# Feed-forward norm weights applied per partition behind the transposes, in one fp32 encoder layer

## Chip, core and metric

The kernel runs on one core of a Trainium2 chip. The metric is the device time of one launch, in microseconds. The engines are TensorE (PE; its weight loads are shown apart as PEld), VectorE (DVE), ScalarE (ACT), GpSimd (POOL) and SyncE (SP, which issues most DMAs). Each has its own instruction stream, and they meet at semaphores only.

## What is computed

One layer for 1024 prompt tokens and 8 x 16 sample tokens, D_MODEL 1024, D_FF 2816, all fp32. Cut to what matters:

```python
xn = rms_norm(x, norm_mix_w)
h, gb, gc, q, k, v, g_conv, g_attn = split(xn @ w_in)
q, k = rms_norm(q per head), rms_norm(k per head)
y_conv = gb * causal_conv3(gc * h)
y_attn = sliding-window attention with sinks (window 128, chunks of 64)
x = x + (sigmoid(g_conv) * y_conv + sigmoid(g_attn) * y_attn) @ w_out
xn = rms_norm(x, norm_ffn_w)        # x / rms(x) * norm_ffn_w, one weight per feature
y = x + (silu(xn @ w_gate) * (xn @ w_up)) @ w_down
```

## The kernel before

The 1152 tokens are 9 tiles of 128 rows. TensorE multiplies in fp32r with a split: each operand is kept as a rounded part (hi) and a rest (lo), and each product is three matmuls (`PASSES`). ACT makes the hi part by a copy, DVE or POOL the lo part by a subtraction.

The order of the work is written out by hand for each engine, and the stages are these.

1. First norm and values (0 to 49 us). For each tile ACT squares the row and takes the root (`norm_stats`), DVE scales the row by 1/rms and by the weight row (`norm_scale`, L1084), PE transposes the 8 blocks (`norm_transpose`), ACT writes the hi part of the transposed activations (`norm_hi_part`), DVE the lo part (`norm_lo_part`), and PE multiplies with the value columns in two halves of the features (`v_unit`). The first half needs the split weight slab 0, the second one slab 1; both are split by ACT (`split_hi`, L721) and POOL (`split_lo`, L508). PE transposes tiles 0 and 1 before the first product, and on ACT the statistics of tile 1 stand before the hi part of tile 0. DVE waits for the weight row before anything else (L1095).
2. Keys and queries with their head norms (49 to 188 us): PE feature products (L1504), per head sums on PE (`head_sums`), square root on ACT, reciprocal on DVE.
3. Attention laid between the feature products of the other projections (188 to 538 us). For each of 16 steps and 3 parts of a step, PE makes scores (`s1`), ACT the exponentials (`exps`), DVE the denominators, PE transposes the probabilities (`s2`) and multiplies with the values (`s3`). `s1` of a part waits until the exponentials of the part before have read the scores. In the first part the last `head_sums` stands in the middle of the feature product (hook 2, that is, before the third of its 8 groups of matmuls), and ACT splits a weight slab (L873) before the first exponentials.
4. Remaining projections (538 to 812 us) and the output projection (812 to 919 us).
5. The feed-forward part (919 us to the end), in two passes over the tokens (tiles 0 to 3, then 4 to 8) and 11 chunks of the hidden features. The gate and up projections use a fast matrix scheme with 7 products in place of 8: activations are cut in 2 x 2 blocks (features by tokens: B11, B12, B21, B22), and from them come T1 = B12 - B11, T2 = B22 - T1, T4 = B21 - T2, T3 = B22 - B12. The blocks stand transposed in PSUM, [128 features, 4 feature tiles, tokens]. `mix_copies` (ACT, L954) copies B11, B22 and B21 to SBUF, and `mix` (DVE, L1332) makes the four differences, in the order T1, T2, T4, T3. `mix_hi` (ACT) and `mix_lo` (DVE, POOL) split the seven blocks. There are five mixes: mix(0) and mix(1) for the first pass, with 128-token blocks; mix(2) for the sample tile, with 64-token blocks, in chunk 3; mix(3) and mix(4) for the second pass, between the passes.

Around mix(0) and mix(1) the streams are these. PE does the last 18 row units of the output projection (L1729, `LAST_ROWS`), with `mix_transposes(0)` after unit 9 and `mix_transposes(1)` after unit 12. `mix_transposes(1)` waits until mix(0) has been read. Row unit n waits until DVE has added unit n-4 to X (`last_add`, L1356). DVE does the additions, and between them mix(0) after addition 8, the weight sums of the next unit (`weight_sums(1)`, four instructions) after addition 10, and mix(1) after addition 12; addition 13 stands behind mix(1). ACT does the copies of mix(0), then scales tiles 2 and 3 (`norm_scale_act`, L983), then the hi parts. POOL multiplies tiles 2 and 3 by the weight row (L691) and then makes lo parts.

The weight row of the feed-forward norm is a [128, 1024] tile that SP loads by a broadcast DMA (L440). In mix(2), which stands inside a pair of projections, DVE's next instruction is the fourth block sum of the pair (L1399), for which PE's sixth product waits. In the border between the passes, DVE goes through h_lo, weight sums, mix(3), `norm_scale` of tile 7, four row additions, two lo parts, mix(4), lo parts and additions, and weight sums again.

Of the kernel before, what the change touches and what calls it, by code (L numbers as in the profile page):

```python
# [160 lines left out]
def build(nc, io):  # L161
    ctx = ExitStack()
    with ctx:
# [72 lines left out]
        cwT = sb("cwT", [P, 3, KT])  # L236
        qnw = sb("qnw", [P, 1])
# [13 lines left out]
        rows_st, rows_cw = A[:, 1, 4 * P:5 * P], A[0:24, 1, 5 * P:6 * P]  # L251
# [122 lines left out]
        def _(sp):  # L374
# [65 lines left out]
            sp.dma_start(wbc_f[:, :], io["norm_ffn_w"][0].partition_broadcast(P)).then_inc(wbc_in, 16)  # L440
# [47 lines left out]
        def _(gp):  # L488
# [35 lines left out]
            gp.dma_start(rows_cw, io["conv_w"][0].rearrange("w (j c) -> (w j) c", c=P)).then_inc(const_in, 16)  # L524
            for s in range(2):
                gp.dma_start(qnw[HD * s:HD * (s + 1), :], io["q_norm_w"].rearrange("a d -> d a")).then_inc(const_in, 16)
                gp.dma_start(knw[HD * s:HD * (s + 1), :], io["k_norm_w"].rearrange("a d -> d a")).then_inc(const_in, 16)
# [99 lines left out]
            for i in range(2):  # L627
                for j in range(4):
                    slab = Slab(Q_SLAB + j + 1, 4, i)
                    gp.wait_ge(w_hi, slab.n + 1)  # L630
                    for g in range(NG):
# [7 lines left out]
                        if (i, j, g) == (1, 2, 2):  # L639
# [3 lines left out]
                            gp.wait_ge(const_in, 16 * 15)  # L643
# [43 lines left out]
            for t in (2, 3):  # L687
                gp.wait_ge(d_free, LAST_BASE + LAST_POS[1, t] + 1)
                for h in range(4):
                    part = slice(h * 2 * P, (h + 1) * 2 * P)  # L690
                    ins = gp.tensor_tensor(xw_f[t - 2][:, 4 * h:4 * h + 4, :],  # L691
                                           X[:, t, part].rearrange("p (k c) -> p k c", k=4),
                                           wbc_f[:, part].rearrange("p (k c) -> p k c", k=4), ALU.mult)
                ins.then_inc(xw_pool, 1)
# [20 lines left out]
        def _(act):  # L715
# [40 lines left out]
            norm_stats(0, 1)  # L756
# [6 lines left out]
            for t in range(NT):  # L763
                norm_hi_part(t)
                if t + 2 < NT:
                    norm_stats(0, t + 2)
                if t == 0:
                    split_hi(Slab(1))
# [45 lines left out]


# [250 lines left out]
        def _(dve):  # L1066
# [5 lines left out]
            def norm_scale(ph, t):  # L1072

                xn, wbc = ((xn_p, wbc_p), (xn_f, wbc_f))[ph]
# [9 lines left out]
                dve.scalar_tensor_tensor(out=xn[:, pos % 2, :], in0=X[:, t, :], scalar=rms[:, t:t + 1], in1=wbc[:, :],  # L1084
# [18 lines left out]
            dve.wait_ge(const_in, 16 * 15)  # L1103
            def head_scale(bank, w, out, weight=None):
# [11 lines left out]
            dve.wait_ge(smallT, 2)  # L1116
# [132 lines left out]
            dve.wait_ge(small_done, 2)  # L1249
# [79 lines left out]
            def mix(i):  # L1329

                def step(x, a, b):
                    dve.tensor_tensor(mix_cols(xc_f, i, x), a, b, ALU.subtract).then_inc(xc_T, 1)  # L1332

                dve.wait_ge(xc_copy, 3 * i + COPY_POS[B11])
                step(T1, mix_block(i, "B12"), mix_cols(xc_f, i, B11))
                dve.wait_ge(xc_copy, 3 * i + COPY_POS[B21 if i == 2 else B22])
                dve.wait_ge(xc_T, 4 * i + T_POS[T1])
                step(T2, mix_block(i, "B22"), mix_cols(xc_f, i, T1))
                dve.wait_ge(xc_copy, 3 * i + COPY_POS[B21])
                dve.wait_ge(xc_T, 4 * i + T_POS[T2])  # L1340
                step(T4, mix_block(i, "B21"), mix_cols(xc_f, i, T2))
# [579 lines left out]
```

## Time and profile before

| | us |
|---|---|
| median of 3 runs (lowest, highest) | 1702.14 (1701.66, 1703.0) |
| the profiled execution's own time | 1702.15 |
| its span | 1700.4 |
| PE busy | 1673.7 |
| DVE busy | 959.4 |
| POOL busy | 886.6 |
| ACT busy | 694.9 |

The span is the time from the first to the last instruction in the trace; the launch adds some 1.8 us around it. PE is busy 98% of it. The granted TensorE clock of the whole execution was 0.998. A span this full means that only PE's own work and its few waits count: what any other engine does costs nothing until PE waits for it.

### The profile page before, as it was taken

To read this page: it belongs to the slowest core of one execution; us is meant where nothing else is said; L and a number is where in the kernel's file an instruction comes from. 1 tells how busy PE (TensorE), PEld (TensorE's weight loads), DVE (VectorE), ACT (ScalarE), POOL (GpSimd) and SP (SyncE) were. 2 spreads that over 40 slices of the span, in tenths; PEclk is the share of its full clock that TensorE was granted. 3 is DMA by queue.
4 is the path that set the end of the run, shared out by engine and by line. 5 is a ranking of instruction groups with operands and counts; after the bars stand their busy time and mean duration, and the time that the engine had idled before them with its cause. 6 is when DMAs were issued, how large, how long until landed. Compare 5 with 4: busy or idle time off the path is not lost.

```text
span 1700.4 us, 27837 instructions
## 1 busy us (share of the span) xinstructions
PE 1673.7 (98%) x10510; PEld 1567.6 (92%) x10510; DVE 959.4 (56%) x1520; ACT 694.9 (41%) x1567; POOL 886.6 (52%) x808
## 2 busy tenths in 40 slices
PE   7999999999999999999999999999999999999999
PEld 7999888899889999999888899999989999999998
DVE  5466665636563412322568666757777555655555
ACT  6333566636665111111116444454454333333331
POOL 3544443333431212121239887887889656666662
PEclk9999999999999999999999999999999999999999
DMA  5211111111110111114121333233233222222222
GB/s 176 47 38 37 47 33 35 41 30 46 33 32 26 50 38 38 50 37 161 39 87 38 100 99 112 88 101 112 100 118 106 92 83 74 76 86 80 83 87 74
DMA packets 136057, 120.29 MB, mean 71 GB/s; under 512 B 24195, under 2 KB 117663, under 8 KB 135937
## 3 DMA queue, kind: packets, MB, share of 16 engines
q1 hardware_dynamic: 130400, 115.89, 21.7%
q10 hardware_dynamic: 4896, 2.36, 0.5%
q8 instruction: 76, 1.25, 0.3%
q0 software_dynamic: 640, 0.43, 0.1%
q14 instruction: 45, 0.36, 0.1%
HBM read 113.33 MB, written 5.32 MB: 70 GB/s over the span
## 4 chain that ended last, share of the span: by engine, by line
PE 94%; DVE 3%; issue 1%; ACT 1%; DMA 0%; SPq 0%; POOL 0%; DVEq 0%; ACTq 0%
PE banks L1504 37%; PE banks L1790 28%; PE banks L1851 15%; PE banks L1729 5%; PE banks L1667 2%; PE banks L1649 2%; PE banks L1527 1%; PE banks L1629 1%; PE banks L1540 1%; PE banks L1638 0%; DMA X<-in_x_prompt 0%; DVE w_sums L1327 0%; DVE xc_full L1332 0%; DVE w_sums L1324 0%; PE banks L1672 0%
## 5 line engine op out<-in xcount | busy, mean ns | idle before, releaser
L1504 PE MATMUL banks<-x_hi,w_hi 128*128 128x384 f32 x1200 | 410.7, 342 | 0.0
L1504 PE MATMUL banks<-x_hi,w_lo 128*128 128x384 f32 x1200 | 401.7, 335 | 0.0
L1504 PE MATMUL banks<-x_lo,w_hi 128*128 128x384 f32 x1200 | 401.6, 335 | 0.0
L1790 PE MATMUL banks<-xc_hi,ring_a 128*128 128x256 f32 (+1 forms) x1200 | 249.2, 298 | 3.9 <-DVE u L1399 3.9
L1504 PEld LDWEIGHTS banks<-x_hi,w_hi 128*128 128x128 f32 x1200 | 225.4, 188 | 4.4
L1504 PEld LDWEIGHTS banks<-x_lo,w_hi 128*128 128x128 f32 x1200 | 225.6, 188 | 0.0
L1504 PEld LDWEIGHTS banks<-x_hi,w_lo 128*128 128x128 f32 x1200 | 225.3, 188 | 0.0
L508 POOL TENSOR_TENSOR w_lo<-w_raw,w_hi 128x1024 fp32r<-128x1024 f32 x31 | 81.6, 2631 | 272.6 <-ACT w_hi L721 272.6
L1790 PEld LDWEIGHTS banks<-xc_hi,ring_a 128*128 128x128 f32 x1200 | 197.8, 191 | 4.5 <-DVE u L1399 4.1
L675 POOL TENSOR_TENSOR ring_a<-raw_f,ring_a 128x512 fp32r<-128x512 f32 x133 | 190.1, 1441 | 21.2 <-ACT ring_a L949 20.2
L516 POOL TENSOR_TENSOR w_lo<-w_raw,w_hi 128x256 fp32r<-128x256 f32 x84 | 60.7, 756 | 228.2 <-ACT w_hi L721 228.2
L1790 PE MATMUL banks<-xc_lo,ring_a 128*128 128x256 f32 (+1 forms) x600 | 178.3, 297 | 0.0
L1437 DVE TENSOR_TENSOR X<-banks,X 128x512 f32<-128x512 f32 x190 | 123.3, 684 | 36.6 <-PE banks L1851 36.6
L1790 PE MATMUL banks<-xc_hi,ring_o 128*128 128x256 f32 (+1 forms) x640 | 134.7, 296 | 0.0
L1851 PE MATMUL banks<-ring_a,h_act 128*128 128x512 f32 x570 | 132.5, 390 | 0.0
L1851 PEld LDWEIGHTS banks<-ring_a,h_act 128*128 128x128 f32 x570 | 106.1, 188 | 22.6 <-DVE X L1437 1.2
L675 POOL TENSOR_TENSOR ring_a<-w_sums,ring_a 128x512 fp32r<-128x512 f32 x63 | 88.1, 1398 | 74.4 <-ACT ring_a L949 74.4
L721 ACT ACTIVATE w_hi<-w_raw 128x1024 fp32r<-128x1024 f32 x60 | 63.5, 1058 | 151.8 <-PE banks L1504 89.8
L1790 PEld LDWEIGHTS banks<-xc_lo,ring_a 128*128 128x128 f32 x600 | 114.6, 191 | 0.4
L949 ACT ACTIVATE ring_a<-raw_f 128x512 fp32r<-128x512 f32 x133 | 81.8, 625 | 78.1 <-PE banks L1851 54.2
L1790 PEld LDWEIGHTS banks<-xc_hi,ring_o 128*128 128x128 f32 x640 | 105.7, 190 | 0.2
L1107 DVE RECIPROCAL branch<-branch 128x384 f32<-128x384 f32 x30 | 76.6, 2552 | 48.7 <-ACT branch L791 48.7
(229 smaller groups left out, 3414.3 us busy)
## 6 DMA issues: line engine op xcount, KB each, us to landing
w_raw<-in_w_in SPq DMA_DIRECT2D x104, 256.0 KB, 3.1
raw_f<-in_w_gate SPq DMA_DIRECT2D x88, 256.0 KB, 3.0
raw_f<-in_w_up SPq DMA_DIRECT2D x88, 256.0 KB, 3.2
raw_f<-in_w_down SPq DMA_DIRECT2D x88, 256.0 KB, 2.8
X<-in_x_prompt SPq DMA_DIRECT2D x16, 512.0 KB, 8.9
w_raw<-in_w_out SPq DMA_DIRECT2D x16, 256.0 KB, 3.0
out_y_prompt<-X SPq DMA_DIRECT2D x16, 256.0 KB, 2.0
X<-in_x_sample SPq DMA_DIRECT2D x2, 512.0 KB, 12.0
```

The source lines that it names most:

```text
L508: gp.tensor_tensor(ws[slab.slot][1][:, :], raw[slab.slot][:, :], ws[slab.slot][0][:, :].bitcast(F32), ALU.subtract).then_inc(w_lo, 1)
L516: ins = gp.tensor_tensor(ws[slab.slot][1][:, part], raw[slab.slot][:, part], ws[slab.slot][0][:, part].bitcast(F32), ALU.subtract)
L675: gp.tensor_tensor(slot_view(n, 1), slot_source(n), slot_view(n, 0).bitcast(F32), ALU.subtract).then_inc(f_lo, 1)
L721: act.activation(ws[slab.slot][0][:, :], raw[slab.slot][:, :], ACT.Copy).then_inc(w_hi, 1)
L949: act.activation(slot_view(n, 0), slot_source(n), ACT.Copy).then_inc(f_hi, 1)
L1107: dve.reciprocal(kr[:, bank[0], :], kr[:, bank[0], :]).then_inc(h_rs, 1)
L1437: dve.tensor_tensor(x, banks[:, row_bank(n), :], x, ALU.add).then_inc(y_free, 1)
L1504: mm = pe.matmul(banks[:, bank, 0:G], ws[slot][w][:, kt * P:(kt + 1) * P], xs[x][:, kt, g * G:(g + 1) * G], start=(kt == 0 and n == 0), st ...
L1649: mm = pe.transpose(banks[:, 5 + k, h * P:(h + 1) * P], Pb[:, (3 * t + u) % 2, h, k * P:(k + 1) * P], ident[:, :])
L1729: mm = pe.matmul(banks[:, bank, :], acts[act_slot][:, k, x, t * P:(t + 1) * P], ws[slot][w][:, k * 512:(k + 1) * 512], start=(k == 0 and n ...
L1790: mm = pe.matmul(banks[:, bank, 0:nb], ring(n)[:, w, k * P:(k + 1) * P], xc[x][:, X_OF_PROD[j], k, 0:nb], start=(start and k == 0 and z == 0),
L1851: mm = pe.matmul(banks[:, row_bank(n), :], rows, ring(SLOT0[r] + 2 * hf + k)[:, w, :], start=(k == 0 and o == 0), stop=(k == 1 and o == 2))
```

## The change

The weight of the feed-forward norm is held as `ffn_w` and `minus_ffn_w`, [128, 8], one value per partition and feature tile, loaded as 8 rows by POOL, transposed on PE with the other small tables and copied out twice by DVE. The broadcast row, DVE's wait for it and POOL's multiplications are gone. Rows are scaled by 1/rms alone. The weights come in where the transposed blocks are read from PSUM: a copy becomes four activations with a per-partition scale, a difference becomes four `scalar_tensor_tensor` with a per-partition scalar. Two edits concern the order: tile 0 is finished first in stage 1, and the exponential table, the head sums and the first exponentials come ahead in stage 3.

```diff
+        ffn_w = sb("ffn_w", [P, KT])
+        minus_ffn_w = sb("minus_ffn_w", [P, KT])
@@ SP
             sp.wait_ge(m_lo, 4)
-            sp.dma_start(wbc_f[:, :], io["norm_ffn_w"][0].partition_broadcast(P)).then_inc(wbc_in, 16)
@@ POOL
+            gp.dma_start(rows_fw, io["norm_ffn_w"][0].rearrange("(j c) -> j c", c=P)).then_inc(const_in, 16)
-            for t in (2, 3):
-                gp.wait_ge(d_free, LAST_BASE + LAST_POS[1, t] + 1)
-                for h in range(4):
-                    part = slice(h * 2 * P, (h + 1) * 2 * P)
-                    ins = gp.tensor_tensor(xw_f[t - 2][:, 4 * h:4 * h + 4, :],
-                                           X[:, t, part].rearrange("p (k c) -> p k c", k=4),
-                                           wbc_f[:, part].rearrange("p (k c) -> p k c", k=4), ALU.mult)
-                ins.then_inc(xw_pool, 1)
@@ ACT, stage 1
             split_hi(Slab(0))
-            norm_stats(0, 1)
             for t in range(NT):
                 norm_hi_part(t)
+                if t == 0:
+                    norm_stats(0, 1)
+                    split_hi(Slab(1))
                 if t + 2 < NT:
                     norm_stats(0, t + 2)
-                if t == 0:
-                    split_hi(Slab(1))
@@ ACT, stage 3
+            act.activation(spare[:, 0:1], eps[:, :], ACT.Exp)
-                    split_hi(Slab(PAIR_SLAB + t + 1, 10, i), "f", PAIR_FEAT + 10 * i + t - 1)
+                    if (i, t) != (0, 0):
+                        split_hi(Slab(PAIR_SLAB + t + 1, 10, i), "f", PAIR_FEAT + 10 * i + t - 1)
                     for u in range(3):
                         exps(i, t, u)
+                        if (i, t, u) == (0, 0, 0):
+                            split_hi(Slab(PAIR_SLAB + 1), "f", PAIR_FEAT - 1)
@@ ACT, mix_copies and norm_scale_act
-                    act.activation(mix_cols(xc_f, i, x), mix_block(i, name), ACT.Copy).then_inc(xc_copy, 1)
+                    row = 4 if name in ("B21", "B22") else 0
+                    for k in range(4):
+                        ins = act.activation(mix_cols(xc_f, i, x)[:, k, :], mix_block(i, name)[:, k, :], ACT.Copy,
+                                             scale=ffn_w[:, row + k:row + k + 1])
+                    ins.then_inc(xc_copy, 1)
-                act.wait_ge(xw_pool, t - 1)
-                act.activation(xn_f[:, t % 2, :].rearrange("p (k c) -> p k c", c=HD), xw_f[t - 2], ACT.Copy,
-                               scale=rms[:, t:t + 1]).then_inc(xn_act, 1)
+                act.activation(xn_f[:, t % 2, :], X[:, t, :], ACT.Copy, scale=rms[:, t:t + 1]).then_inc(xn_act, 1)
@@ DVE, norm_scale and the first tiles
+                if ph == 1:
+                    dve.tensor_scalar(xn_f[:, pos % 2, :], X[:, t, :], rms[:, t:t + 1], None, ALU.mult).then_inc(xn_ready, 1)
+                    return
+                if q == 0:
+                    dve.wait_ge(wbc_in, 16)
-            dve.wait_ge(wbc_in, 16)
             norm_scale(0, 0)
-            norm_scale(0, 1)
             for t in range(NT):
                 norm_lo_part(t)
+                if t == 0:
+                    norm_scale(0, 1)
                 if t + 2 < NT:
                     norm_scale(0, t + 2)
+            dve.tensor_copy(ffn_w[:, :], banks[:, 7, P + 24:P + 32]).then_inc(small_done, 1)
+            dve.tensor_scalar(minus_ffn_w[:, :], banks[:, 7, P + 24:P + 32], -1.0, None, ALU.mult).then_inc(small_done, 1)
@@ DVE, mix
-                def step(x, a, b):
-                    dve.tensor_tensor(mix_cols(xc_f, i, x), a, b, ALU.subtract).then_inc(xc_T, 1)
+                def step(x, name, weight, other, op):
+                    for k in range(4):
+                        ins = dve.scalar_tensor_tensor(out=mix_cols(xc_f, i, x)[:, k, :], in0=mix_block(i, name)[:, k, :],
+                                                       scalar=weight[:, k:k + 1], in1=mix_cols(xc_f, i, other)[:, k, :],
+                                                       op0=ALU.mult, op1=op)
+                    ins.then_inc(xc_T, 1)
-                step(T3, mix_cols(xc_f, i, B22), mix_block(i, "B12"))
+                step(T3, "B12", minus_upper, B22, ALU.add)
@@ PE
             norm_transpose(0)
-            norm_transpose(1)
             for t in range(NT):
                 mm = v_unit(t, 0)
                 if t < NT - V_LATE:
                     if t == 0:
+                        norm_transpose(1)
                         pe.wait_ge(w_lo, 2)
+            pe.transpose(banks[:, 7, P + 24:P + 32], rows_fw, ident[0:KT, 0:KT]).then_inc(smallT, 1)
-                            hooks[2] = lambda: head_sums(1, 3 * PAIR_FEAT - 1)
+                            hooks[1] = lambda: head_sums(1, 3 * PAIR_FEAT - 1)
```

## Rows read from the trace of the kernel before

**Rows 1.** Page, part 1: busy time, share and instructions of TensorE.

```profile
PE 1673.7 (98%) x10510; PEld 1567.6 (92%) x10510; DVE 959.4 (56%) x1520; ACT 694.9 (41%) x1567; POOL 886.6 (52%) x808
```

**Rows 2.** Waits of TensorE's matmuls: line, releaser, us in total, times, longest.

```profile
PE banks L1517 <- DVE xn_p L1084: 10.8, 2, 8.3
PE banks L1790 <- DVE u L1399: 4.1, 2, 3.9
PE banks L1729 <- DVE X L1356: 2.5, 1, 2.5
PE banks L1619 <- ACT soft L843: 1.7, 1, 1.7
PE banks L1790 <- DVE gate L1390: 1.5, 1, 1.5
```

**Rows 3.** Timeline, the first 20 us: start, duration, engine, line, idle before.

```profile
8.26 1.94 PE L1517 MATMUL banks<-ident,xn_p 128*128 128x128 f32 x8 [8.26 <-DVE xn_p L1084]
9.30 2.35 POOL L508 TENSOR_TENSOR w_lo<-w_raw,w_hi 128x1024 fp32r<-128x1024 f32 x1 [6.67 <-ACT w_hi L721]
9.47 1.06 ACT L732 ACTIVATE scratch_p<-X 128x1024 f32<-128x1024 f32 x1 [0.26 <-DMA X<-in_x_prompt]
...
13.63 1.04 ACT L721 ACTIVATE w_hi<-w_raw 128x1024 fp32r<-128x1024 f32 x1
...
14.41 0.56 PE L1527 MATMUL banks<-w_hi,x_hi 128*128 128x256 f32 x1
...
17.68 0.58 PE L1527 MATMUL banks<-w_hi,x_hi 128*128 128x256 f32 x1 [0.37 <-POOL w_lo L508]
...
19.03 0.28 PE L1527 MATMUL banks<-w_hi,x_hi 128*128 128x256 f32 x1
```

**Rows 4.** Timeline around the first exponentials.

```profile
190.23 0.51 PE L1540 MATMUL banks<-sq_split,blockones 128*128 128x384 f32 x2
...
192.32 1.28 ACT L840 ACT_TABLE_LOAD   x1
...
195.70 0.40 PE L1619 MATMUL banks<-mask,halves 64*128 64x256 bf16 x4 [1.69 <-ACT soft L843]
```

**Rows 5.** Chain that ended last, 902 to 930 us: start, us, what.

```profile
902.50 0.61 ACT xc_full L954
...
906.01 1.20 DVE X L1356 x2
...
907.84 1.66 DVE w_sums L1324
...
913.54 5.78 PE banks L1729 x18
```

**Rows 6.** Groups of instructions by form: count, busy us, mean ns.

```profile
L954 ACT ACTIVATE xc_full<-banks 128x512 f32<-128x512 f32 x12 | 6.2, 592 | 0.3 <-PE banks L1769 0.3
L847 ACT ACTIVATE probs<-probs,soft 128x256 f32<-128x256 f32 x144 | 62.9, 500 | 72.7 <-DVE soft L1168 72.7
L1134 DVE TENSOR_SCALAR cache_kT<-banks,qnw 128x128 f32<-128x128 f32 x16 | 5.5, 342 | 0.0
```

**Rows 7.** Timeline: four activations with [64, 128] outputs, back to back.

```profile
205.08 1.11 ACT L830 ACTIVATE O<-banks 64x128 f32<-64x128 f32 x4
```

**Rows 8.** Windows: us, busy time of each engine, then clock, DMA share, GB/s.

```profile
912.00:916.00 4.00, 2.46 (x6) 1.98 (x7) 3.79 (x6) 0.49 (x1) 4.00 (x4) 0.65 0.00 0
```

**Rows 9.** Timeline of VectorE and TensorE in chunk 3, where mix(2) stands.

```profile
1022.85 1.47 DVE L1332 TENSOR_TENSOR xc_full<-banks,xc_full 128x256 f32<-128x256 f32 x3
1024.24 0.41 DVE L1332 TENSOR_TENSOR xc_full<-xc_full,banks 128x256 f32<-128x256 f32 x1
1024.57 0.42 DVE L1399 TENSOR_TENSOR u<-banks,u 128x256 f32<-128x256 f32 x1
...
1025.07 0.40 PE L1790 MATMUL banks<-xc_hi,ring_a 128*128 128x256 f32 x2
```

**Rows 10.** Timeline of VectorE between the passes: the scaling of tile 7.

```profile
1258.35 2.33 DVE L1084 SCALAR_TENSOR_TENSOR xn_f<-X,rms,wbc_f 128x1024 f32<-128x1024 f32 x1
```

More of the change, by code:

```diff
@@ L250, in build @@
         kout = A[:, 1, 0:4 * P].rearrange("p (t c) -> p t c", t=2)
-        rows_st, rows_cw = A[:, 1, 4 * P:5 * P], A[0:24, 1, 5 * P:6 * P]
+        rows_st, rows_cw, rows_fw = A[:, 1, 4 * P:5 * P], A[0:24, 1, 5 * P:6 * P], A[0:KT, 1, 6 * P:7 * P]
         tout = U[0:2 + 2 * DEC_B, 0:D]
@@ L642, in _ @@
                             gp.wait_ge(pads_done, 3)
-                            gp.wait_ge(const_in, 16 * 15)
+                            gp.wait_ge(const_in, 16 * 16)
                             gp.wait_ge(consts_made, 11)
@@ L1072, in norm_scale @@
             def norm_scale(ph, t):
-                xn, wbc = ((xn_p, wbc_p), (xn_f, wbc_f))[ph]
                 pos = NORM_POS[t] if ph else t
@@ L1083, in norm_scale @@
                 dve.wait_ge(rms_done, q + 1)
-                dve.scalar_tensor_tensor(out=xn[:, pos % 2, :], in0=X[:, t, :], scalar=rms[:, t:t + 1], in1=wbc[:, :],
+                if ph == 1:
[3 more added lines that the diff above has]
+                    dve.wait_ge(wbc_in, 16)
+                dve.scalar_tensor_tensor(out=xn_p[:, pos % 2, :], in0=X[:, t, :], scalar=rms[:, t:t + 1], in1=wbc_p[:, :],
                                          op0=ALU.mult, op1=ALU.mult).then_inc(xn_ready, 1)
@@ L1093, in norm_lo_part @@
                     dve.tensor_tensor(xs[1][where], src, xs[0][where].bitcast(F32), ALU.subtract).then_inc(norm_lo, 1)
-            dve.wait_ge(wbc_in, 16)
             norm_scale(0, 0)
-            norm_scale(0, 1)
             for t in range(NT):
                 norm_lo_part(t)
+                if t == 0:
+                    norm_scale(0, 1)
                 if t + 2 < NT:
                     norm_scale(0, t + 2)
-            dve.wait_ge(const_in, 16 * 15)
+            dve.wait_ge(const_in, 16 * 16)
             def head_scale(bank, w, out, weight=None):
@@ L1114, in head_scale @@
                 ins.then_inc(bank_free[bank[0]], 1)
-            dve.wait_ge(smallT, 2)
+            dve.wait_ge(smallT, 3)
             dve.tensor_copy(stT[:, :, :, :].rearrange("p b r j -> p (b r j)"), banks[:, 7, 0:P]).then_inc(small_done, 1)
@@ L1247, in min2 @@
                 return i + 1 if attention_on[0] else 2
-            dve.wait_ge(small_done, 2)
+            dve.wait_ge(small_done, 4)
             dve.memset(U[:, 0:2], 0.0).then_inc(merged, 1)
@@ L1329, in mix @@
             def mix(i):
-                def step(x, a, b):
-                    dve.tensor_tensor(mix_cols(xc_f, i, x), a, b, ALU.subtract).then_inc(xc_T, 1)
+                def step(x, name, weight, other, op):
[4 more added lines that the diff above has]
+                    ins.then_inc(xc_T, 1)
+                upper, lower, minus_upper = ffn_w[:, 0:4], ffn_w[:, 4:8], minus_ffn_w[:, 0:4]
                 dve.wait_ge(xc_copy, 3 * i + COPY_POS[B11])
-                step(T1, mix_block(i, "B12"), mix_cols(xc_f, i, B11))
+                step(T1, "B12", upper, B11, ALU.subtract)
                 dve.wait_ge(xc_copy, 3 * i + COPY_POS[B21 if i == 2 else B22])
                 dve.wait_ge(xc_T, 4 * i + T_POS[T1])
-                step(T2, mix_block(i, "B22"), mix_cols(xc_f, i, T1))
+                step(T2, "B22", lower, T1, ALU.subtract)
                 dve.wait_ge(xc_copy, 3 * i + COPY_POS[B21])
                 dve.wait_ge(xc_T, 4 * i + T_POS[T2])
-                step(T4, mix_block(i, "B21"), mix_cols(xc_f, i, T2))
-                step(T3, mix_cols(xc_f, i, B22), mix_block(i, "B12"))
+                step(T4, "B21", lower, T2, ALU.subtract)
+                step(T3, "B12", minus_upper, B22, ALU.add)
             def mix_lo(i, x):
@@ L1356, in last_add @@
                 dve.tensor_tensor(x, banks[:, 4 + n % 4, :], x, ALU.add).then_inc(d_free, 1)
-            dve.wait_ge(wbc_in, 32)
             weight_sums(0)
@@ L1562, in _ @@
                 v_unit(t, 1).then_inc(v_ready, 1)
-            pe.wait_ge(const_in, 16 * 15)
+            pe.wait_ge(const_in, 16 * 16)
             pe.transpose(banks[:, 7, 0:P], rows_st, ident[:, :]).then_inc(smallT, 1)
             pe.transpose(banks[:, 7, P:P + 24], rows_cw, ident[0:24, 0:24]).then_inc(smallT, 1)
+            pe.transpose(banks[:, 7, P + 24:P + 32], rows_fw, ident[0:KT, 0:KT]).then_inc(smallT, 1)
             for a in range(2):
```

## The prediction

> **What bounds the kernel now.** I read the busy times first: TensorE is busy for 1673.7 of 1700.4 us [rows 1], so only its waits can be shortened, and some 27 us is all there is. Its waits by releaser come next [rows 2]: 10.8 us for the first scaled tiles, 4.1 and 2.5 us for DVE behind the first two mixes, 1.7 us for the first exponentials, 1.5 us for DVE at the start of the second pass. All of them lie in four places, and the edits touch all four. The timeline of each place shows which engine is late. At the start it is a chain over DVE, PE, ACT and POOL [rows 3]; at 190 us it is ACT [rows 4]; around the mixes the chain of waits runs on DVE from 903 us until PE's row unit at 913.54 [rows 5]. The reader should see there that DVE has no idle time in that chain: whatever is added to a difference is added to the end.
>
> **The small instructions.** A copy was one activation of 592 ns for 512 columns; a pointer scale costs about 100 ns more, since 256 columns take 500 ns with one [rows 6] (the unscaled slope of 0.8 ns a column gives 390). So 128 columns take about 0.38 us, and start 0.28 us apart, as the four [64, 128] activations do ((1.11 - 0.27)/3) [rows 7]; with the pointer I take 0.29. One copy is 3 x 0.29 + 0.38 = 1.25 us, and the three of a mix end after 11 x 0.29 + 0.38 = 3.6 us, against 1.6.
>
> DVE's nearest row is one operation on [128, 128] from PSUM with a pointer scalar, 342 ns [rows 6]. Independent instructions start 0.08 us before the one ahead has ended (0.41 us long, the next 0.33 us later), and a dependent one 0.11 us after it ((1.47 - 0.41)/2 = 0.53) [rows 9]. A difference of four is 3 x 0.26 + 0.34 = 1.11 us, and four differences, three of them in a dependent chain, take 3 x 1.11 + 2 x 0.1 + 1.0 = 4.5 us, against the 2.9 from 903.1 to 906.0 [rows 5]: 1.7 us more for a mix that DVE alone paces. For 64 columns I take 276 ns: 3.4 us until the next instruction can start, against 1.7 [rows 9].
>
> The Trainium skill (VectorE: DVE Perf Modes, "The DRAIN you can't avoid" and "Rules for kernel authors") says that the next DVE operation does not start until the pipe has emptied, so that the count of operations is to be kept small. By it a difference would be 4 x 0.34 = 1.37 us and a mix another 1.0 us dearer; rows 9 show the overlap of 0.08 us, so I leave this out of the sum.
>
> **Mix(0) and mix(1).** ACT starts the copies at 902.5 [rows 5]. B11 is ready at 903.75, B22 at 904.9, B21 at 906.1, so T4 now waits for ACT, and mix(0) ends at 906.1 + 0.1 + 1.1 + 1.0 = 908.3, against 906.0: 2.3 us. PE's second set of transposes waits for it and loses some 2 us, but PE waited 2.5 us later anyway [rows 2]. DVE then makes two additions, the weight sums, two additions, mix(1) (1.7 us more) and the addition that the last row unit waits for. The weight sums start about 0.6 us behind POOL's first lo part in place of 0.2 us ahead of it, and the first of them was fast while the second took 1.66 us [rows 5]; 0 to 1 us, and I take 0.3. The first product of the feed-forward part starts 2.3 + 1.7 + 0.3 = 4.3 us later; bounds 2.5 (activations 0.2 us apart, differences of 0.9 us) and 5.0. POOL is freed of 6.6 us of multiplications, but its lo parts wait for DVE and ACT, so nothing comes of that here. The scaling of tiles 0 and 1 gets shorter, ahead of a PE that does not wait. The next wait of 3.9 us [rows 2] comes from weight sums that run beside a POOL backlog. POOL is then slightly further on: -0.3 us, between -1 and 0.
>
> **Mix(2).** DVE's L1399 ends at 1024.99 and PE's sixth product begins at 1025.2 (inside the last matmul row) [rows 9]: 0.2 us of slack. T2 waits here for all three copies, 2.9 us after 1021.35, that is 1024.3; then T2, T4 and T3 bring L1399's end to 1027.2. PE waits 2.0 us, which it did not before. Bounds 1.0 and 2.4.
>
> **Between the passes.** Mix(3) ends 1.7 us later. Tile 7 was scaled in 2.33 us [rows 10] and is now a one-tensor operation; I take 0.8 us, with 0.6 and 1.8 as bounds. The two nearly cancel: +0.2 us at the transposes. Mix(4) adds 1.7 us, and from there DVE is busy until the wait of 1.5 us at L1390 [rows 2]. Sum +1.8 us, bounds 1.0 and 2.6. POOL's lo parts wait for the same mix and lose the same time in parallel.
>
> **The start.** Transposes of tile 0 end at 10.2 [rows 3]. ACT writes its two hi parts by 10.8 in place of after the statistics of tile 1, DVE the lo parts by 11.4, POOL's first slab is ready at 11.65 [rows 3], so PE's first product starts at 11.8 and not at 14.4. ACT then does statistics (1.5 us) and slab 1 from 12.1 instead of 13.6 [rows 3], so POOL delivers it 1.5 us earlier, about 16.0; tile 1 is transposed from 14.3 to 16.2 between the halves. The second half starts at 16.3 against 17.7 [rows 3]: 1.4 us. PE ran at half pace until about 19 us, where a matmul takes 0.28 us and not 0.56 [rows 3]. If the fast pace comes at the same time as before, 0.9 us is left; if it comes earlier by the same shift, 2.3. I take -1.7. The table transpose and its wait add 0.1 at most; POOL's extra DMA is issued 20 us before it is needed, and DVE's two small copies stand in an idle stretch of several us.
>
> **The exponentials.** Head sums come one group earlier, 0.5 us [rows 4]; the table load (1.28 us) runs from 190.85, beside DVE's maximum, and the slab split (1.05 us) is out of the way. The first exponential starts at 192.35 and not at 193.62. Of PE's wait of 1.69 us [rows 4] 1.27 goes. The slab is split at 196.6 instead of 191.3, and POOL, queued behind it with its split and the staging of step 1, ends about 205.4; PE needs the staging at 208.6, so this is covered. But POOL now runs beside the small softmax operations of the second part, where 0.35 us were spare. I take -1.1, bounds -0.5 and -1.3. The Trainium skill (ScalarE: Activation LUTs, "What ACT_TABLE_LOAD costs") puts a drain of 1.38 us beside each load of 1.28; the trace shows none (the exponential starts 0.02 us after the load) [rows 4]. With it PE's whole 1.69 would go, 0.6 us more than I take.
>
> **The sum.** -1.7 - 1.1 + 4.3 - 0.3 + 2.0 + 1.8 = +5.0 us on the profiled execution's 1702.15, hence 1707.1; the median, 1702.14, is the same to 0.01 us.
>
> **Rivals.**
> - Hidden small instructions. If four small instructions take no longer than one large one, in a copy and in a difference, nothing moves around the mixes, and the two reorderings are left: 1702.15 - 2.8 = 1699.4, faster. It decides once a difference stays under some 0.8 us. For it speaks that ACT and DVE are idle for half of the span; against it that DVE is never idle in the chain and that a 128-column row is already 342 ns [rows 5, 6]. Chance 0.14.
> - A freed port. POOL stops running beside DVE's weight sums, and four of these take 0.6 us each, as the first, in place of 1.7 [rows 5]: 3.3 us back at mix(1), 1703.8. For it speaks that POOL has 6.6 us less to do; against it that POOL's work beside the sums are lo parts, which stay. Chance 0.21.
> - A cold clock. After PE's wait of 2.5 us the granted clock was 0.65 in a window [rows 8], so matmuls ran at the lower of the two levels (1.2 GHz); the chain's 18 matmuls took 5.8 us in place of 4.1 [rows 5]. If the new waits of 2 us in mix(2) and between the passes do the same, each adds some 1.5 us: 1710.1. For it speaks that they are almost as long, against it that the wait of 1.7 us at 195.70 is followed by matmuls at the full pace. Chance 0.15.
>
> The forecast has 0.50, with 1705 to 1709.5 as its own range. A measurement tells no change apart from one within 0.2%, here 1698.7 to 1705.5. Faster: half of the first rival and a little of the second, 0.10. Slower: the forecast but for its low end (0.42), the cold clock (0.15) and the edge of the second rival: 0.59. Same: 0.31. The range that holds 8 in 10 reaches from the first rival to just above the third: 1699.4 to 1710.8.
>
> **What would show it.** Right: L954 in groups of four 0.29 us apart, four differences of mix(1) in 4.5 us; PE's first product of the pass near 920.7 (919.2 - 2.8 + 4.3); a new PE wait of about 2 us for L1399 in chunk 3; the wait for L1390 near 3 us; the wait for L843 under 0.6 us; the second value half at 16.3 us. Wrong: differences under 0.9 us, no wait in chunk 3, or weight sums behind addition 10 at 0.7 us each.

## The result, and the profile after

| | before | after |
|---|---|---|
| median of 11 runs each, side by side, us | 1702.3 (1701.6 to 1704.5) | 1706.22 (1705.78 to 1706.71) |
| the profiled execution's own time | 1702.15 | 1706.58 |
| its span | 1700.4 | 1704.5 |

The ratio is 1.0022, with a 95% interval of 1.0015 to 1.003: 3.9 us slower. Forecast were 1707.1 us, 1705 to 1709.5 as the likeliest case, and slower as the likeliest sign.

Busy times first (page, part 1), to be held against [rows 1]:

```profile
PE 1674.8 (98%) x10511; PEld 1567.4 (92%) x10511; DVE 962.5 (56%) x1582; ACT 701.7 (41%) x1613; POOL 875.3 (51%) x801
```

TensorE's busy time has grown by 1.1 us, POOL has 11 us less to do, and the kernel is slower. The waits of TensorE's matmuls say where, against [rows 2]:

```profile
PE banks L1528 <- DVE xn_p L1089: 8.1, 1, 8.1
PE banks L1802 <- DVE u L1410: 4.7, 3, 2.8
PE banks L1741 <- DVE X L1368: 4.1, 2, 2.9
PE banks L1781 <- DVE xc_full L1340: 1.8, 1, 1.8
PE banks L1538 <- POOL w_lo L509: 1.7, 1, 1.7
PE banks L1679 <- issue: 1.5, 5, 0.8
PE banks L1802 <- DVE gate L1401: 1.4, 1, 1.4
PE banks L1781 <- issue: 0.8, 1, 0.8
PE banks L1802 <- POOL ring_o L677: 0.5, 1, 0.5
PE banks L1631 <- ACT soft L839: 0.3, 1, 0.3
```

The wait for the scaled tiles fell from 10.8 to 8.1 us, but the one for POOL's first slab (L1538) grew from 0.4 to 1.7, so the start has 1.4 us less to wait. The wait for the exponentials fell from 1.7 to 0.3. In exchange the row units wait 4.1 us in two places instead of 2.5 in one, the transposes of the second mix wait 1.8 us, u (L1410) is waited for three times instead of twice, and one of the waits "issue" of L1679 has grown from 0.2 to 0.8 us. Between the passes the transposes of mix(4) wait for a new 0.8 us (L1781, "issue", right behind mix(3)) and a product for 0.5 us of POOL's lo part.

**A ledger.** I took five marks from each trace, each of them the start of some work: VectorE's last RECIPROCAL of 384 columns ahead of the attention (where the kernel's start ends), the scores `s1` of the second part, `mix_transposes(0)`, the first product of the feed-forward part, and `mix_transposes(3)`. The last column reaches to the end of the span. The table gives the time from one mark to the next.

| | to the last reciprocal | to s1 | to mix_transposes(0) | to the first product | to mix_transposes(3) | to the end |
|---|---|---|---|---|---|---|
| before | 187.43 | 8.27 | 704.85 | 18.61 | 316.58 | 464.66 |
| after | 185.95 | 6.89 | 705.63 | 22.65 | 317.26 | 466.12 |
| difference | -1.48 | -1.38 | +0.78 | +4.04 | +0.68 | +1.46 |

The differences add to +4.1, as the spans do. Of +0.68, -1.0 lies at the next wait (TensorE resumes at 941.39 instead of 940.44, 0.95 us later after a product that was 1.96 us later) and +1.69 in mix(2).

Now each place by its rows. The timeline of the first 20 us of the kernel after, against [rows 3]:

```profile
8.11 1.94 PE L1528 MATMUL banks<-ident,xn_p 128*128 128x128 f32 x8 [8.11 <-DVE xn_p L1089]
...
11.76 0.55 PE L1538 MATMUL banks<-w_hi,x_hi 128*128 128x256 f32 x1 [1.72 <-POOL w_lo L509]
...
13.07 2.71 POOL L509 TENSOR_TENSOR w_lo<-w_raw,w_hi 128x1024 fp32r<-128x1024 f32 x1 [1.45 <-ACT w_hi L715]
...
14.46 1.91 PE L1528 MATMUL banks<-ident,xn_p 128*128 128x128 f32 x8
...
16.02 0.56 PE L1538 MATMUL banks<-w_hi,x_hi 128*128 128x256 f32 x1
...
17.40 0.28 PE L1538 MATMUL banks<-w_hi,x_hi 128*128 128x256 f32 x1
```

The reader should see the first product at 11.76 us, the transposes of tile 1 between the halves, the second half at 16.02 instead of 17.68, and the fast pace (0.28 us a matmul) at 17.40, 1.5 us earlier than in the kernel before (18.91): the pace came earlier with the work. The first product of tile 2 follows at 18.91 instead of 20.54.

Timeline of the attention's first two parts, against [rows 4]:

```profile
189.37 1.28 ACT L810 ACT_TABLE_LOAD   x1
...
190.27 0.17 DVE L1163 SCALAR_TENSOR_TENSOR soft<-sinkb,soft 128x4 f32<-128x4 f32 x1
...
190.78 0.46 ACT L836 ACTIVATE probs<-banks,soft 128x256 f32<-128x256 f32 x1
...
195.96 2.80 POOL L517 TENSOR_TENSOR w_lo<-w_raw,w_hi 128x256 fp32r<-128x256 f32 x4 [8.14 <-ACT w_hi L715]
197.38 0.70 DVE L1163 SCALAR_TENSOR_TENSOR soft<-sinkb,soft 128x4 f32<-128x4 f32 x1
198.12 0.66 DVE L1166 TENSOR_TENSOR soft<-soft,sinkb 128x4 f32<-128x4 f32 x1
198.71 1.21 DVE L1149 COPY probsT<-banks 128x1024 f32<-128x1024 f32 x1
...
200.02 1.08 PE L1679 MATMUL banks<-probsT,v_stage 128*64 128x256 f32 x8 [0.83 <-issue]
```

The first exponential starts at 190.78 instead of 193.62, behind an earlier table load. In the second part the small instruction that took 0.17 us takes 0.70, with POOL's slab split beside it, and TensorE waits 0.83 us for the copy behind it (L1149).

Around the mixes, the chain that ended last, to be held against [rows 5] (start, us, what):

```profile
901.58 1.14 DVE xc_full L1340 x4
...
906.20 1.20 DVE X L1368 x2
907.40 0.80 DVE w_sums L1329
...
908.22 1.68 DVE w_sums L1331
...
913.27 1.20 DVE X L1368 x2
914.47 1.05 DVE xc_full L1340 x4
...
919.00 0.61 DVE X L1368
...
919.65 1.64 PE banks L1741 x6
```

One difference is four instructions and 1.14 us, two of them follow at a distance of 1.24 us, and mix(1) takes 4.53 us from 914.47 to 919.00. The chain has no idle time, now until TensorE's last two row units at 919.65.

Groups by form of the kernel after, against [rows 6], and the windows against [rows 8]:

```profile
L1340 DVE SCALAR_TENSOR_TENSOR xc_full<-banks,ffn_w,xc_full 128x128 f32<-128x128 f32 x48 | 13.5, 343 | 3.2 <-ACT xc_full L955 2.3
L955 ACT ACTIVATE xc_full<-banks,ffn_w 128x128 f32<-128x128 f32 x48 | 12.8, 416 | 1.4 <-PE banks L1781 1.4
```

```profile
912.00:916.00 4.00, 2.07 (x7) 1.70 (x8) 3.90 (x9) 0.41 (x2) 4.00 (x4) 0.88 0.00 0
916.00:920.00 4.00, 2.85 (x8) 1.70 (x8) 3.90 (x13) 2.12 (x4) 2.16 (x2) 0.69 0.00 0
940.00:944.00 4.00, 2.61 (x15) 2.61 (x16) 3.08 (x6) 1.07 (x3) 4.00 (x4) 0.79 0.30 93
944.00:948.00 4.00, 4.00 (x28) 4.00 (x28) 3.12 (x5) 0.24 (x1) 3.65 (x3) 0.78 0.27 96
1026.00:1034.00 8.00, 6.43 (x41) 5.68 (x40) 6.31 (x19) 2.78 (x9) 1.94 (x2) 1.00 0.45 134
```

The kernel before has the same second stretch at the lower clock, behind its wait of 3.9 us:

```profile
940.00:944.00 4.00, 3.56 (x17) 3.56 (x18) 2.51 (x5) 0.61 (x1) 4.00 (x5) 0.57 0.36 119
```

Both kernels thus have two such stretches here: one around the last row units, one behind the wait for u that follows 20 us later.

In chunk 3 the fourth block sum stands behind mix(2) and TensorE waits, against [rows 9]:

```profile
1024.86 1.82 DVE L1340 SCALAR_TENSOR_TENSOR xc_full<-banks,ffn_w,xc_full 128x64 f32<-128x64 f32 x8 [0.24 <-ACT xc_full L955]
1026.61 0.85 DVE L1340 SCALAR_TENSOR_TENSOR xc_full<-banks,minus_ffn_w,xc_full 128x64 f32<-128x64 f32 x4
1027.37 0.41 DVE L1410 TENSOR_TENSOR u<-banks,u 128x256 f32<-128x256 f32 x1
1027.84 0.39 PE L1802 MATMUL banks<-xc_hi,ring_a 128*128 128x256 f32 x1 [1.57 <-DVE u L1410]
```

And between the passes, against [rows 10]:

```profile
1257.37 3.59 DVE L1340 SCALAR_TENSOR_TENSOR xc_full<-banks,ffn_w,xc_full 128x128 f32<-128x128 f32 x12
1262.17 1.79 DVE L1085 TENSOR_SCALAR xn_f<-X,rms 128x1024 f32<-128x1024 f32 x1
1264.02 1.09 PE L1781 MATMUL banks<-ident,xn_f 128*128 128x128 f32 x8 [0.86 <-DVE xn_f L1085]
```

The scaling of tile 7 fell from 2.33 us to 1.79, not to 0.8.

### The profile page after: what moved, and what is told of

The parts are those of the page before. It is cut to its first block, busy times and chain, and to the rows that moved or that the text cites. A ratio compares the mean times of both kernels' runs of the same rounds, so it can differ in the third digit from the quotient of the medians.

```text
span 1704.5 us, 27939 instructions
## 1 busy us (share of the span) xinstructions
PE 1674.8 (98%) x10511; PEld 1567.4 (92%) x10511; DVE 962.5 (56%) x1582; ACT 701.7 (41%) x1613; POOL 875.3 (51%) x801
## 4 chain that ended last, share of the span: by engine, by line
PE 94%; DVE 3%; POOL 1%; issue 1%; ACT 1%; DMA 0%; SPq 0%; DVEq 0%; POOLq 0%; ACTq 0%
PE banks L1515 37%; PE banks L1802 28%; PE banks L1863 15%; PE banks L1741 5%; PE banks L1679 2%; PE banks L1661 2%; PE banks L1538 2%; PE banks L1641 1%; DVE xc_full L1340 1%; PE banks L1551 1%; POOL xc_lo L684 1%; PE banks L1528 0%; PE banks L1650 0%; PE banks L1684 0%; PE banks L1628 0%
```

## The experiments

Each kernel ran 6 to 11 times, next to 28 to 30 runs of the kernel before on the same chip. "Against before" is the difference of those medians, with the ratio's 95% interval. The changed kernel stands at +3.9 us by the same measure. The kernel before scattered by 4 us, which is what makes the intervals wide; the runs of each experiment lie within 1 to 2.7 us. The experiments ran in three series, in which the median of the kernel before was 1702.43 (e1 to e4), 1701.93 (e5 to e8) and 1702.42 us (e9 to e12). A difference between two kernels of different series is uncertain by about that half microsecond; where the argument needs less, it rests on the traces.

### Only the order: e1

```
 kernel before + the diff's hunks "ACT, stage 1", "ACT, stage 3", "PE", and norm_scale(0, 1) behind norm_lo_part(0)
 (ffn_w, mix_copies, mix, norm_scale of the second norm: as before)
```

> The kernel before with the two changes of order alone (tile 0 first in stage 1; exponential table, head sums and first exponentials ahead), the weight row kept. Theory (the parts add up as the two traces say): the start gives 1.5 us, the exponentials give 1.4 and 0.8 of that is lost again in the second part of the step, because GpSimd's slab split now runs beside VectorE's small softmax instructions; nothing later changes: -2.1 us, 1700.2 us. Rival (an earlier start is absorbed by waits further on, as in the waits for DMA or POOL): within 0.5 us of the kernel before, 1702.3. Rival (the 0.8 us lost comes from the weight edits, not from the order): -2.9 us, 1699.4.

Measured: 1700.06 us, -2.4 us against before, ratio 0.9986 (0.9977 to 0.9995). The first theory holds: 1700.2 was expected, and the 0.8 us lost in the attention is lost without the weight edits too (its trace has 705.75 us from s1 to `mix_transposes(0)`). What each of the two changes of order gives is read from the traces only; no run has one without the other.

### Only the weights: e2

```
 changed kernel - the same hunks
```

> The changed kernel with both changes of order undone, so only the weights per partition are left. Theory: the four small instructions in a copy and a difference cost 4.0 us up to the first product of the feed-forward part, -1.0 at the next wait, 1.7 in mix(2) and 1.4 between the passes: +6.1 us, 1708.4 us. Rival (part of the loss comes from the order, for instance by a shift of the DMA or POOL against the rest): under +5, below 1707.3.

Measured: 1708.22 us, +5.8 us, ratio 1.0034 (1.0022 to 1.0046). The parts add up: -2.4 + 5.8 = +3.4, beside +3.9 for both.

### One instruction for a difference: e3, and for a copy: e4

```
# e3, in mix()
-                    for k in range(4):
-                        ins = dve.scalar_tensor_tensor(... [:, k, :] ..., scalar=weight[:, k:k + 1], ...)
...
+                    dve.tensor_tensor(mix_cols(xc_f, i, x), a, b, ALU.subtract).then_inc(xc_T, 1)
# e4, in mix_copies()
-                    for k in range(4):
-                        ins = act.activation(... [:, k, :] ..., scale=ffn_w[:, row + k:row + k + 1])
...
+                    act.activation(mix_cols(xc_f, i, x), mix_block(i, name), ACT.Copy).then_inc(xc_copy, 1)
```

> The changed kernel with each difference as one instruction without a weight (so the features' weights are left out of the differences and the output is not the layer's); the copies stay in four. Theory (VectorE's chain sets the end, and it is the differences that lengthen it): mix(0) gets 1.0 us shorter, because T4 now waits for the third copy of ACT, mix(1) 1.65 us, mix(2) 1.0 us, between the passes 1.5 us; some 0.5 us come back as a longer next wait: -4.7 us from the changed kernel, about 1701.5 us. Rival (ACT's copies in four are the bound): under 2 us gained, above 1704.2.

> The changed kernel with each copy as one activation without a scale (so the weights are left out of the copied blocks and the output is not the layer's); the differences stay in four. Theory (VectorE's chain is the bound): the first difference of mix(0) and of mix(3) starts 0.65 us earlier, T2 of mix(2) no longer waits 0.24 us for a copy, mix(1) gains nothing: -1.5 us from the changed kernel, about 1704.7 us. Rival (ACT's copies are the bound): 2 us for each of mix(0), mix(2) and mix(3): about 1701 us.

Measured: e3 1700.61 us, -1.8 us against before, ratio 0.999 (0.9981 to 0.9999), 5.6 us below the changed kernel; e4 1706.05 us, +3.6 us, ratio 1.002 (1.0011 to 1.0029), 0.2 to 0.3 us below it. Both point the same way: VectorE's differences are the whole loss, ACT's copies next to none of it. e4 missed by 1.2 to 1.4 us: mix(0) did start 0.5 us earlier behind `mix_transposes(0)` (2.58 us for 3.11), but the ledger of its trace has 22.13 us to the first product (0.5 less) and 466.07 us between the passes and after them (nothing less), where mix(3) starts behind weight sums and not behind the copies. e3 has 19.83 and 463.63 us there.

### One scalar_tensor_tensor of 512 columns: e8

```
-                    for k in range(4):
-                        ins = dve.scalar_tensor_tensor(... [:, k, :] ..., scalar=weight[:, k:k + 1], ...)
...
+                    dve.scalar_tensor_tensor(out=mix_cols(xc_f, i, x), in0=mix_block(i, name),
+                                             scalar=weight[:, 0:1], in1=mix_cols(xc_f, i, other), op0=ALU.mult, op1=op)
...
```

> The changed kernel with each difference as one scalar_tensor_tensor over all 512 columns, with the first feature tile's weight for all four (so the weights of three feature tiles in four are wrong in the differences); the copies stay in four. It tells the price of the count from the price of the operation. Theory (a 128-column instruction costs its fixed part three times more): one instruction takes about 0.70 us against 1.12 us for four, and the time is that of the single tensor_tensor, -5.6 us from the changed kernel, 1700.6 us. Rival (scalar_tensor_tensor is itself slower than tensor_tensor, as the row scalings of 1.53 and 2.33 us for 1024 columns could mean): 0.9 us or more for each, above 1703.5 us.

Measured: 1700.55 us, -1.4 us, ratio 0.999 (0.9981 to 0.9999). The group of its differences:

```profile
L1339 DVE SCALAR_TENSOR_TENSOR xc_full<-banks,ffn_w,xc_full 128x512 f32<-128x512 f32 x12 | 9.0, 748 | 3.5 <-ACT xc_full L955 2.9
```

748 ns against 689 for the plain difference (8.3 us for 12) and 1.12 us for four of 128 columns. The operation costs 0.06 us, its cutting in four another 0.4.

### The slab split in the attention: e5 and e9

```
# e5: split_hi(Slab(PAIR_SLAB + t + 1, ...)) ahead of exps(0, 0, 0) again, the rest as changed
# e9, POOL
+                    if (i, t) == (0, 0):
+                        gp.wait_ge(soft_done, 8)
                     split_lo_quarters(Slab(PAIR_SLAB + t + 1, 10, i))
```

> The changed kernel with the slab split before the first exponentials again, as in the kernel before; the early table load and the head sums one group earlier stay. Theory (the 0.8 us of TensorE's wait in the second part, at 200.0 us, is GpSimd's split running beside VectorE's small softmax instructions): the first exponential starts 1.05 us later (191.8 us), the wait for L839 grows from 0.3 to about 1.3 us, the small instructions take 0.17 us again in place of 0.7 and the 0.8 us at 200.0 goes: +0.2 us from the changed kernel, 1706.4 us. Rival (the wait at 200.0 us has another cause): it stays, and the time is +1.0 us, 1707.2 us.

Measured: 1707.29 us, +5.4 us, ratio 1.0027 (1.0017 to 1.0038), 1.1 us above the changed kernel (1.4 by the differences from before). By the time alone the rival was right: a wait of 0.6 us stays. But its trace shows why:

```profile
197.56 1.43 POOL L612 TENSOR_TENSOR q_lo<-O,q_hi 128x256 fp32r<-128x256 f32 x2
```

```profile
198.26 0.75 DVE L1160 SCALAR_TENSOR_TENSOR soft<-sinkb,soft 128x4 f32<-128x4 f32 x1
199.04 0.31 DVE L1163 TENSOR_TENSOR soft<-soft,sinkb 128x4 f32<-128x4 f32 x1
```

POOL's staging has moved into the place of the split. So the theory had to be widened from "the split" to "any work of POOL", and e9 tests that.

> The changed kernel in which GpSimd's first slab split in the attention waits until VectorE has done the small softmax instructions of the second part (soft_done 8). The kernel with the slab split ahead kept a wait of 0.6 us although the split was elsewhere, because GpSimd's staging then ran beside those instructions. Theory (any work of GpSimd beside VectorE's small instructions makes them slow): with GpSimd idle there the two take 0.17 us each in place of 0.70 and 0.66, the copy L1149 starts 1.0 us earlier and TensorE's wait of 0.8 us at 200.0 goes; GpSimd ends 1.7 us later, still before TensorE needs its staging: -0.8 us from the changed kernel, 1705.4 us. Rival (the small instructions are slow for a reason of their own, such as ACT's slab split): they stay at 0.7 us, 1706.2 us or more.

Measured: 1705.27 us, +2.9 us, ratio 1.0016 (1.0007 to 1.0025), 0.95 us below the changed kernel. Timeline of VectorE and POOL there:

```profile
196.64 0.16 DVE L1165 SCALAR_TENSOR_TENSOR soft<-sinkb,soft 128x4 f32<-128x4 f32 x1
196.84 0.16 DVE L1168 TENSOR_TENSOR soft<-soft,sinkb 128x4 f32<-128x4 f32 x1
...
197.08 2.81 POOL L517 TENSOR_TENSOR w_lo<-w_raw,w_hi 128x256 fp32r<-128x256 f32 x4 [10.01 <-DVE soft L1168]
```

With POOL idle beside them both take 0.16 us, and the distance from s1 to `mix_transposes(0)` is 704.54 us instead of 705.63. The widened theory holds, and its rival, ACT's slab split, falls: POOL alone was moved.

### mix(2) one instruction later: e6

```
-                if (p, c, m) == (0, TAIL_CHUNK, 1):
-                    mix(2)
                 ...
                 dve.tensor_tensor(u3, banks[:, 3, 0:nb], u3, ALU.add).then_inc(c22_done, 1)
+                if (p, c, m) == (0, TAIL_CHUNK, 1):
+                    mix(2)
```

> The changed kernel with mix(2) moved by one instruction, behind the fourth block sum of the pair (L1410), so that TensorE's sixth product of that pair does not wait for it. Theory (that product is the only thing that mix(2) holds up in chunk 3): the wait goes and nothing takes its place, -1.8 us from the changed kernel, 1704.4 us. Rival (VectorE's later instructions of the pair are as urgent, and the wait moves to the next product or to the down rows): 1706.2 us.

Measured: 1705.15 us, +3.2 us, ratio 1.0015 (1.0006 to 1.0024), 1.1 us below the changed kernel (0.7 by the differences from before). The wait of 1.57 us is gone, and its ledger has 315.95 us to `mix_transposes(3)` instead of 317.26. A part comes back: a down row waits 0.3 us for VectorE's later instructions. The truth lies between the two, nearer to the theory by the ledger.

This trace shows one thing more. Until chunk 3 the kernel is the changed one, but its profiled execution has no slow clock behind the wait for u at 940 us. In its place stand waits of 0.2 us for ACT's product copy and 1.6 us for the third block sum (L1399). TensorE's third group of products with `ring_a` starts 33.23 us after the first product of the feed-forward part, against 33.37 us in the changed kernel. So the slow stretch there costs next to nothing: VectorE's sums would have held TensorE up for as long.

### Weight sums out of the chain: e7, e10, e11

```
             for n in range(14):
                 last_add(n)
                 ...
-                if n == 10:
-                    weight_sums(1)
# in the first pair, behind the third block sum
+                    if (p, c) == (0, 0):
+                        weight_sums(1)
# e7: on e1.   e10: on e6.   e11: e7, and weight_sums(2) behind the fourth block sum of the second pair
```

> The kernel before with both changes of order and no weight edit, and the weight sums of the second unit (four instructions, 5.7 us) moved out of VectorE's chain ahead of the feed-forward part, to behind the third block sum of its first pair. Theory (VectorE's chain alone delays the first product): that product starts 3.4 us earlier (the wait of 2.5 us and some of the slow clock after it go), and since VectorE stays full until the next wait, 2.6 us come back there: -0.8 us from the kernel with the order alone, about 1699.3 us. Rival (GpSimd's lo parts are the next bound of the first product): no gain, 1700.1 us. Rival (the sums run in VectorE's idle time): the full 3.4 us, 1696.7 us.

> The changed kernel with mix(2) behind the fourth block sum (as in the run before, -1.1 us) and the weight sums of the second unit moved into the first pair. Theory (what the small instructions cost is what VectorE's chain has no room for, so room helps the changed kernel as much as the kernel with the order alone or more): the first product of the feed-forward part comes about 4.3 us earlier, and two thirds or more of it come back at the next waits, as in the kernel with the order alone: about 1703.5 us. Rival (ACT's copies in four are now the bound of mix(1), and GpSimd's lo parts of the products): no more than the 1.1 us of mix(2), 1705.1 us.

> The kernel with the order alone and the second unit's weight sums in the first pair (1699.0 us), and the third unit's weight sums moved behind the fourth block sum of the second pair, so that TensorE's wait of 1.9 us at 935.7 goes. Theory (that wait was VectorE's order and nothing else): -1.5 us, 1697.5 us. Rival (GpSimd, which needs those sums for its lo parts, becomes late and TensorE waits for it instead): no gain, 1699.0 us or more.

Measured: e7 1698.96 us, -3.0 us, ratio 0.9979 (0.997 to 0.9988); e10 1703.05 us, +0.6 us, ratio 1.0004 (0.9995 to 1.0013), 3.2 us below the changed kernel, of which 1.1 are those of e6; e11 1699.26 us, -3.2 us, ratio 0.9981 (0.9972 to 0.999). TensorE's waits in e7 from 890 to 1000 us:

```profile
PE banks L1796 <- DVE u L1405: 1.9, 1, 1.9
PE banks L1796 <- DVE gate L1394: 1.6, 1, 1.6
PE banks L1796 <- POOL ring_a L675: 1.2, 1, 1.2
PE banks L1796 <- issue: 0.9, 1, 0.9
PE banks L1735 <- DVE X L1362: 0.7, 1, 0.7
```

The first product comes 15.42 us after `mix_transposes(0)`, against 18.82 in e1: the 3.4 us that were expected. But 2.2 us come back until `mix_transposes(3)`: a wait for POOL's lo part (1.2), one of 0.9 us that names no releaser, and a new one for the third block sum (1.6), while the wait for u falls from 3.6 to 1.9. The list is not a sum. The slow clock behind u, which e1 has, is missing in e7 (granted clock 1.000), and the wait for the third block sum stands in its place, as in e6. That wait is therefore not a cost of the moved sums. e10 does the same in the changed kernel (18.71 us instead of 22.65). In e11 the wait for u goes, and in its place stand 2.0 us for ACT's product copy and 0.8 for POOL: by the time the rival was right, by the cause only in part, since it had named POOL alone. Here VectorE, ACT and POOL are late together, and moving these sums only changed who is named.

### The best of it: e12

e7 with the wait of e9 on POOL.

> The kernel with the order alone and the second unit's weight sums in the first pair (1699.0 us), with GpSimd's first slab split in the attention held as in e9. Theory: the two act in different stages and add up: -0.8 us, 1698.2 us. Rival (the 0.8 us is absorbed later): 1699.0 us.

Measured: 1697.53 us, -4.9 us, ratio 0.9971 (0.996 to 0.9982), the fastest of all. It is 1.4 us below e7 (1.9 by the differences from before), more than the 0.8 expected; the intervals of the two overlap, so the sum is shown by the traces (704.78 us from s1 to `mix_transposes(0)`, against 705.59 in e7) more than by the times. It is below both kernels of the comparison, and it keeps the weight row: no weight is held per partition in it.

## Why the prediction was right, step by step

- **The start**, -1.7: measured -1.48 in the pair of traces. The fast pace came earlier by the whole shift, for which the forecast had 2.3 us, but only 1.6 us came of it (tile 2's first product at 18.91 for 20.54). The -1.7 was near because it stood between two cases, of which the one that came about was sized too large. Executions of kernels with the same start differ by 1.0 us here: the last reciprocal starts at 185.16 to 186.19 in the 12 kernels with the new start, at 186.92 and 187.43 in the two with the old one, so -1.6 on the mean. Marks as forecast: 11.76 for 11.8, second half at 16.02 for 16.3.
- **The exponentials**, -1.1: the scores of the second part came 1.38 us earlier, and 0.78 us were given back behind them, -0.6 in all. The step named the place (POOL beside the small softmax instructions of the second part) and priced it too low, because it took 0.35 us of spare time as cover. The term was 0.5 us too good.
- **Mix(0) and mix(1)**, +4.3: measured +4.04. Differences in groups of four were put at 1.11 us and took 1.12 to 1.14; the instruction at 342 ns and took 343. Mix(0) +2.3 (to the additions, 3.51 to 5.79 us), mix(1) 4.53 us for 4.5. The copies were 416 ns apiece for 380, but followed each other by 0.25 us instead of 0.29, so the third block was there 3.2 us after the first copy began and not 3.6. That T4 would wait for ACT did not come about: VectorE started the first difference at 901.58 and never stopped. The 2.3 us were right for another reason: the first difference starts 1.17 us behind the first copy instead of 0.63, and the differences take 4.62 us instead of 2.88 (0.5 + 1.7). The weight sums took 0.2 us more, for 0.3. e3 and e4 settle which engine it is, 5.6 us for the differences and 0.3 for the copies.
- **The next wait**, -0.3, bounds -1 and 0: -1.0, the lower bound. The first sum of the third unit took 0.72 us instead of 1.76. POOL was 1.0 us further on, as the forecast had it, but not done: it works without a pause beside the sums in both kernels. The sum began 0.17 us before the end of one of POOL's instructions (934.13 us, end at 934.30); in the kernel before it began 0.08 us after the start of one. So the size of this term hangs on how two streams meet and was partly luck. Of the "freed port" rival nothing was there; the sums at 908 us stayed at 1.7 us, as the forecast had said against it.
- **Mix(2)**, +2.0: +1.69. The fourth block sum ended at 1027.78; everything there ran 0.93 us later than in the kernel before, so this answers to 1026.85, where 1027.2 was forecast.
- **Between the passes**, +1.8: +1.37. Here two sizes were off and nearly cancelled. Tile 7's scaling was put at 0.8 us and took 1.79 (2.33 before); the lo parts behind mix(4) took 0.81 and 0.67 us in place of 1.32 and 1.19, 1.0 us less in sum, which was not in the forecast. VectorE also began mix(3) 0.6 us sooner after `mix_transposes(3)` (18.99 us for 19.56). One sign failed: the wait for the gate sum (L1401, L1390 before) was to grow to about 3 us and stayed at 1.4. TensorE lost the time ahead of it, in the new waits of 0.8 us behind mix(3) and 0.5 us for POOL.
- **The rivals.** "Hidden small instructions" fell: four took 1.12 us, above its limit of 0.8. "A cold clock": the waits of 1.6 and 0.9 us in mix(2) and between the passes brought no slow clock (1.00 from 1026 to 1034 us); it was slow only where it had been before, around the last row units (0.88 and 0.69) and behind the wait for u (0.79 and 0.78). The forecast had seen the first of these places and not the second (0.57 in the kernel before). The rival is not dead for all executions: the profiled one of e10 has a third slow stretch between the passes (0.90 and 0.67 from 1258 to 1266 us), behind waits of 0.9 and 0.9 us, as long as those of the changed kernel there. No run shows what decides it.

The sum was +5.0 on the profiled execution and the traces show +4.1; the runs' medians 3.9. What e1 and e2 add is that the two halves of the change are independent: -2.4 for the order, +5.8 for the weights. POOL's 6.6 us of multiplications, the obvious saving, bought little: with single differences (e3) the changed kernel is as fast as the order alone, 1700.61 and 1700.06, though it is rid of them. What its shorter scaling and lo parts give between the passes (463.63 us to the end against 464.70 in e1) the copies in four take again ahead of the first product (19.83 against 18.82).

## What to carry to other kernels

Cutting an instruction in four to give each part its own scalar costs its fixed part three more times; that is free on an engine with idle time and full price on the one in the chain, so ask of each copy and difference which it stands on. Work taken off an engine that is not late (here POOL's multiplications) buys nothing by itself. When an early start brings a stage forward, look at what other engines then do beside it: a held transfer or split of another engine can be worth more than the engine's idle time suggests.

## What the runs showed of the hardware

- VectorE's instructions on 4 columns with both operands in SBUF took 0.16 us alone and 0.66 to 0.75 us beside POOL (after, e5), which is what one of POOL's four split instructions takes (2.80 / 4 = 0.70). In the changed kernel the first of them starts at 197.38 us, where by this estimate one of POOL's begins (195.96 + 2 x 0.70 = 197.36), and ends with it. The 512-column sums of two SBUF operands took 0.68 us alone and 1.7 to 1.8 beside POOL; four differences with an operand in PSUM took 1.12 us with POOL busy. The Trainium skill (SBUF — State Buffer, "SBUF: two separate sides") has the two engines share one pair of ports as a lock that the later one waits for during a whole instruction; the 0.70 us agree. Four columns were enough to cost TensorE 0.8 us.
- A scaling of 1024 columns with one tensor took 1.39 and 1.79 us in the changed kernel, the one with two tensors 1.94 and 2.33 us at the same two places: dropping the second tensor saved a quarter.
- Four independent instructions of 343 ns took 1.12 us, 0.26 us apart. The forecast weighed the Trainium skill's rule on the pipe that has to empty (VectorE: DVE Perf Modes, "The DRAIN you can't avoid") and left it out; that section itself lets an instruction that is not held start earlier, and the trace agrees with that.
- In the feed-forward part TensorE's granted clock fell to the lower level around its waits of 2.5 to 3.9 us: 0.65 and 0.57 in windows of the kernel before, 0.69 to 0.88 in the changed one. Length alone does not decide it: in e6 the wait for u of 1.9 us brought none, and in e10 two waits of 0.9 us with a stretch of work between them did. In e7, where the wait ahead of the last row unit is 0.7 us, the granted clock is 1.00 from 908 to 920 us, and the six matmuls behind that wait are over within 1.7 us.
